# A decoder block on eight cores: order of the conditioning products, x's last tiles and the first feed-forward blocks

## What was changed

TensorE's conditioning products move from behind all 16 tiles of x to between tiles 11 and 12; feed-forward block 0 comes between tiles 13 and 14, block 1 behind tile 15; the broadcasts of row blocks 2 and 3 follow the two feed-forward blocks. ScalarE's and VectorE's programs are put in the same order: hT blocks 0 and 1 earlier, tiles 14 and 15 behind the first two gate products, hT blocks 2 and 3 behind those. Tiles 13 to 15 all use banks 4 and 5.

```diff
--- before.py
+++ after.py
@@ -153,14 +153,14 @@
 
 
 def x_banks(t, k):
-    return (t.ps[4], t.ps[5]) if k % 2 == 0 else (t.ps[0], t.ps[1])
+    return (t.ps[4], t.ps[5]) if k % 2 == 0 or k > 12 else (t.ps[0], t.ps[1])
 
 
 def pe_x_tile(pe, t, s, k):
     pe.wait_ge(s.xin[k % 4], 16 * (k // 4 + 1))
     for half in range(2):
         if k >= 2:
-            pe.wait_ge(s.x_act if half == 0 else s.x_dve, k - 1)
+            pe.wait_ge(s.x_act if half == 0 else s.x_dve, k if k > 12 else k - 1)
         for j in range(4):
             dc = half * 4 + j
             i = pe.transpose(out=x_banks(t, k)[half][:, j * 128:(j + 1) * 128], in_=t.xs[k % 4][:, dc * 128:(dc + 1) * 128],
@@ -854,7 +854,7 @@
 
 def pe_ffn_body(pe, t, s, i):
 
-    for tb in range(1, 4):
+    for tb in range(1 if i else 2, 4):
         pe_ffn_in(pe, t, s, i, tb)
     for g in range(4):
         for r in ROUNDS[g]:
@@ -899,13 +899,11 @@
 
     if i == 0:
         dve_x_block(dve, t, s, 2, 0)
-        dve_ffn_in(dve, t, s, 0, 0)
         dve_x_block(dve, t, s, 2, 1)
-        dve_ffn_in(dve, t, s, 0, 1)
+        dve_ffn_in(dve, t, s, 0, 2)
+        dve_ffn_in(dve, t, s, 0, 3)
         dve_x_block(dve, t, s, 3, 0)
-        dve_ffn_in(dve, t, s, 0, 2)
         dve_x_block(dve, t, s, 3, 1)
-        dve_ffn_in(dve, t, s, 0, 3)
     else:
         for n in range(8):
             dve_w_sums(dve, t, s, 2, 1, n)
@@ -941,13 +939,12 @@
 
     if i == 0:
         act_x_block(act, t, s, 2, 0)
-        act_ffn_in(act, t, s, 0, 0)
         act_x_block(act, t, s, 2, 1)
-        act_ffn_in(act, t, s, 0, 1)
+        act_ffn_in(act, t, s, 0, 2)
+        act_ffn_in(act, t, s, 0, 3)
+        act_x_rstd(act, t, s, 3)
         act_x_block(act, t, s, 3, 0)
-        act_ffn_in(act, t, s, 0, 2)
         act_x_block(act, t, s, 3, 1)
-        act_ffn_in(act, t, s, 0, 3)
     else:
         act_ffn_in(act, t, s, 2, 2)
         act_ffn_in(act, t, s, 2, 3)
@@ -1038,46 +1035,69 @@
 
 def pe_start(pe, t, s):
     pe.wait_ge(s.id32, 16)
-    for k in range(NT):
+    for k in range(12):
         pe_x_tile(pe, t, s, k)
-        if k in (5, 9, 13):
+        if k in (5, 9):
             pe_x_bcast(pe, t, s, k // 4 - 1)
+    pe_mod0(pe, t, s)
+    pe_x_tile(pe, t, s, 12)
+    pe_x_tile(pe, t, s, 13)
+    pe.wait_ge(s.x_act, 12)
+    pe.wait_ge(s.x_dve, 12)
+    pe_ffn_in(pe, t, s, 0, 0)
+    pe_x_bcast(pe, t, s, 2)
+    pe_x_tile(pe, t, s, 14)
+    pe_x_tile(pe, t, s, 15)
+    pe_ffn_in(pe, t, s, 0, 1)
     pe_x_bcast(pe, t, s, 3)
-    pe_mod0(pe, t, s)
-    pe_ffn_in(pe, t, s, 0, 0)
 
 
 def act_start(act, t, s):
-    for k in range(NT):
+    for k in range(13):
         act_x_tile(act, t, s, k)
         if k == 3:
             act.wait_ge(s.const0, 3 * 16)
             act.activation(out=t.c_bf[:, :], in_=t.c_sb[:, :], func=AF.Silu).then_inc(s.cact, 1)
-        if k in (6, 10, 14):
+        if k in (6, 10):
             act_x_rstd(act, t, s, k // 4 - 1)
-    act_x_rstd(act, t, s, 3)
     act.wait_ge(s.mod, 2)
     act_x_h(act, t, s, 0)
+    act_x_tile(act, t, s, 13)
     act_x_h(act, t, s, 1)
+    act_ffn_in(act, t, s, 0, 0)
+    act_ffn_in(act, t, s, 0, 1)
+    act_x_tile(act, t, s, 14)
+    act_x_rstd(act, t, s, 2)
+    act_x_tile(act, t, s, 15)
 
 
 def dve_start(dve, t, s):
     dve.memset(t.ones32[:, :], 1.0).then_inc(s.ones, 1)
     dve.memset(t.nhalf[:, :], -0.5).then_inc(s.ones, 1)
     dve.memset(t.eps[:, :], EPS).then_inc(s.ones, 1)
-    for k in range(NT):
+    for k in range(12):
         dve_x_tile(dve, t, s, k)
-        if k % 4 == 0 and k:
+        if k in (4, 8):
             dve_x_diag(dve, t, s, k // 4 - 1)
         if k % 4 == 3:
             dve_x_var(dve, t, s, k // 4)
         if 8 <= k:
             for dc in (2 * (k % 4), 2 * (k % 4) + 1):
-                dve_x_norm(dve, t, s, k // 4 - 2, dc)
-    dve_x_diag(dve, t, s, 3)
+                dve_x_norm(dve, t, s, 0, dc)
     dve_mod0(dve, t, s)
     dve_x_h(dve, t, s, 0)
+    for half in range(2):
+        dve_x_tile(dve, t, s, 12 + half)
+        for dc in range(4 * half, 4 * half + 4):
+            dve_x_norm(dve, t, s, 1, dc)
     dve_x_h(dve, t, s, 1)
+    dve_x_diag(dve, t, s, 2)
+    dve_ffn_in(dve, t, s, 0, 0)
+    dve_ffn_in(dve, t, s, 0, 1)
+    dve_x_tile(dve, t, s, 14)
+    dve_x_tile(dve, t, s, 15)
+    dve_x_var(dve, t, s, 3)
+    dve_x_diag(dve, t, s, 3)
```

## The computation

```python
c_act = jax.nn.silu(c)
mod = (c_act @ w_cond[l] + b_cond[l]).reshape(B, N_SUB, N_MOD, D)
h = modulate(x, g_norm[l, 0], mod[:, 0, 0], mod[:, 0, 1])   # rmsnorm(x, g) * (1 + scale) + shift
x = x + 0.5 * mod[:, 0, 2][:, None, :] * swiglu(h, w_ffn1_in[l], w_ffn1_out[l])
...
def swiglu(h, w_in, w_out):
    a, b = jnp.split(h @ w_in, 2, axis=-1)
    return (jax.nn.silu(a) * b) @ w_out
```

## The kernel as it stood

| | before |
|---|---|
| time, median of 3 runs | 2243.81 us (2241.34 to 2244.52) |
| profiled execution, its own time | 2241.76 us |
| its span, slowest core (6) | 2240.2 us |
| spans of the eight cores | 2226.8 to 2240.2 us |
| TensorE busy | 2115.6 us (94%) |
| VectorE / ScalarE / GpSimd busy | 1230.7 / 940.7 / 329.7 us |
| chain that ended last | TensorE 84%, VectorE 6%, DMA 4%, issue 3% |

### One profiled run, no edit

How to read it: one execution, slowest core, us unless ns; L and a number is a source line. 1 busy time by engine, 2 the same in 40 slices (tenths; PEclk the granted TensorE clock), 3 DMA queues, 4 the chain that set the end, 5 groups by cost and what they waited for, 6 DMA issues and landing times.

```text
span 2240.2 us, 37078 instructions; the slowest of 8 cores (2226.8 to 2240.2 us)
## 1 busy us (share of the span) xinstructions
PE 2115.6 (94%) x12053; PEld 1043.1 (47%) x12272; DVE 1230.7 (55%) x2134; ACT 940.7 (42%) x1403; POOL 329.7 (15%) x350
## 2 busy tenths in 40 slices
PE   4899999999999999989899999999999999999998
PEld 3444444444444444435565555544444444444444
DVE  2765666657466666664544444322223776677656
ACT  4531241445444454424567777611111551422432
POOL 1100100022012111122232222310001210000001
PEclk6899999999999999999999999999999999999999
DMA  9766756455016152421222220799985032323303
GB/s 220 109 74 91 94 76 95 57 80 108 8 41 104 41 97 48 78 61 26 31 30 33 34 33 21 123 234 245 226 240 128 1 47 38 57 40 51 43 10 151
DMA packets 201400, 186.43 MB, mean 83 GB/s; under 512 B 73528, under 2 KB 174904, under 8 KB 196608
## 3 DMA queue, kind: packets, MB, share of 16 engines
q0 software_dynamic: 124608, 85.01, 29.2%
q1 hardware_dynamic: 76608, 99.04, 15.2%
HBM read 231.27 MB, written 25.17 MB: 114 GB/s over the span
## 4 chain that ended last, share of the span: by engine, by line
PE 84%; DVE 6%; DMA 4%; issue 3%; ACT 1%; POOL 1%; DVEq 0%; ACTq 0%; SPq 0%; POOLq 0%
PE psum L670 21%; PE psum L845 12%; PE psum L1206 9%; PE psum L1915 5%; PE psum L1902 5%; PE psum L1689 5%; PE psum L1203 5%; PE psum L1638 4%; PE psum L1662 4%; PE psum L1931 2%; PE psum L1633 2%; PE psum L1966 2%; DMA xs<-x 2%; DMA wCf<-w_cond 1%; PE psum L417 1%
## 5 line engine op out<-in xcount | busy, mean ns | idle before, releaser
L845 PE MATMUL psum<-act,wB 128*128 128x512 bf16 x1376 | 314.2, 385 | 3.9 <-DVE xT L893 2.1
L893 DVE SCALAR_TENSOR_TENSOR xT<-psum,gatef,xT 128x512 f32<-128x512 f32 x256 | 190.6, 750 | 109.6 <-PE psum L845 97.5
L670 PE MATMUL psum<-hT,wU 128*128 128x512 bf16 x937 | 223.7, 379 | 1.5
L845 PEld LDWEIGHTS psum<-act,wB 128*128 128x128 bf16 x1408 | 138.5, 99 | 174.6 <-issue 20.1
L1751 ACT ACTIVATE d_P<-psum,abias 128x1024 bf16<-128x1024 f32 x200 | 192.2, 985 | 63.0 <-PE psum L1662 34.8
L1689 PE MATMUL psum<-d_V,d_P 128*128 128x129 bf16 x2176 | 177.0, 221 | 11.3 <-DVE d_oall L1788 10.5
L1689 PEld LDWEIGHTS psum<-d_V,d_P 128*128 128x128 bf16 x2176 | 139.9, 98 | 67.8 <-issue 34.2
L670 PE MATMUL psum<-hs,ws 128*128 128x512 bf16 x631 | 156.7, 379 | 0.5
L670 PEld LDWEIGHTS psum<-hT,wU 128*128 128x128 bf16 x960 | 93.3, 98 | 111.7 <-issue 0.8
L1353 DVE SCALAR_TENSOR_TENSOR r_R<-r_R,psum 128x512 f32<-128x512 f32 x120 | 82.1, 684 | 110.7 <-PE psum L1259 107.0
L1638 PE MATMUL psum<-hT,wB 128*128 128x512 bf16 x476 | 132.5, 379 | 10.8 <-DVE d_Q L1773 4.5
(11 more groups left out here) (199 smaller groups left out, 3384.6 us busy)
## 6 DMA issues: line engine op xcount, KB each, us to landing
m_g<-ret_sp SPq DMA_DIRECT2D x32, 1024.0 KB, 9.2
wU<-w_ffn_in POOLq DMA_DIRECT2D x44, 512.0 KB, 9.0
wCf<-w_cond POOLq DMA_DIRECT2D x14, 1024.0 KB, 16.3
wB<-w_ffn_out POOLq DMA_DIRECT2D x10, 1024.0 KB, 11.2
m_din<-diff_sp SPq DMA_DIRECT2D x12, 768.0 KB, 9.3
xs<-x SPq DMA_DIRECT2D x16, 512.0 KB, 11.2
ret_sp<-r_gst SPq DMA_DIRECT2D x16, 512.0 KB, 2.6
out<-ost SPq DMA_DIRECT2D x16, 512.0 KB, 2.7
```

Of the source, the lines that this page charges most:

```text
L670: m = pe.matmul(bank[:, :], lhsT=w[:, k, :], rhs=h[:, k, :], start=first and k == 0, stop=last and k == 3, skip_group_check=True)
L845: o = pe.matmul(po[:, :], lhsT=wo[:, k, dc * 128:(dc + 1) * 128], rhs=t.act[:, FT_PLACE[FT_OF[q][k]], tsl(tb)], start=(q, k) == terms[0], ...
L893: dve.scalar_tensor_tensor(out=t.xT[:, dc, tsl(tb)], in0=t.ps[OUT_BANK[i][m]][:, :], scalar=t.gatef[:, i * 8 + dc:i * 8 + dc + 1], in1=t.x ...
```

## Measured

Run time went up by 0.9%.

| | before | changed |
|---|---|---|
| median of all runs | 2244.7 us (19 runs) | 2281.69 us (19 runs) |
| counted runs, median | 2244.5 us (14 runs) | 2253.5 us (12 runs) |
| counted runs, mean | 2244.1 us | 2264.5 us |
| ratio of the counted runs, 95% interval | | 1.009 (1.0061 to 1.012) |
| profiled execution, its own time | 2241.76 us | 2252.68 us |

Not counted are the runs that the ratio leaves out as slow, in which one die was over 1% longer than the other at a lower clock, or which were over 1.5% above the fastest of their kernel.

The account below looks back on a forecast made before the run. TensorE was taken as the bound. Delays along VectorE's chain put the last gate product at 116.7 us instead of 108.1, a shift of 8.3 us kept to the end: 2252 us, range 2246 to 2258.

Parts of the forecast that it names:

- The start, bound by a load: First feed-forward block on TensorE: its second weight load lands at 72.1 us unmoved, so it starts at best 2.4 us earlier.
- The work moved behind the start: TensorE behind the first block's start: transposes of x's last two tiles and two broadcasts add 3.7 us, against 2.0 us old stall.
- The chain to hT block 2: VectorE's x blocks wait for tile 15's chain, 88.1 instead of 76.16 us; hT ready near 95.4 us, TensorE stalls 3 us.
- The stall before hT block 3: Fourth hT block, behind VectorE's two gate products, comes near 104.7 us against 103 for the third product block's end: 2.3 us more.
- The sum: VectorE's last gate product moves from 108.1 to 116.7 us; TensorE's third product of the first round waits for it: shift 8.3 us.
- Nothing behind gives it back: After the first round's third product: the 8.3 us shift stays to the end, since TensorE is the bound.
- the last step, from the shift to the time of all runs: Whole kernel: with the 8.3 us shift kept, 2252 us, range 2246 to 2258; slower 83%.

## Looking back

### Why the prediction held in its mechanism and missed in its range

The forecast was slower by 8 us, 2252 us with a range of 2246 to 2258 us. The mean of the twelve runs that the ratio takes came out at 2264.5 us against 2244.1 us, a ratio of 1.009 or 20 us. Of these, 8 us are the cost of the new order, as forecast; the other 12 us come from five of the twelve runs, which stood near 2281 us. Both kernels were timed together on three occasions, and these are the figures of the first.

**The main cause of the loss.** The mark used below is the third Strassen product of the first round, the first one that needs the last gate product of the four feed-forward blocks. Tiles 14 and 15 of x, and with them all that VectorE, ScalarE and GpSimd make of them, were put behind the first feed-forward block, and the making of hT blocks 2 and 3 behind two gate products each. So TensorE does work behind its start that it had done in idle time before, and the helpers come too late for it. From the first block to the third product of the first round the changed kernel takes 43.6 us against 34.2 us before (mean of the cores). With the two tiles alone put back ahead of the first block it took 38.9 us (2247.1 us in all); with the helpers' order of before as well, and only the conditioning products left early, 33.7 us (2242.8 us in all, not told from before: ratio 1.000, 0.9974 to 1.0026). So, put back in this order, 4.7 us belong to the place of the tiles and 5.2 us to the order of the helpers and the broadcasts that go with it. Of the tiles' share about half is TensorE's own: what it does between the first and the second block fell from 3.3 to 0.9 us, and its stall before the third block from 2.9 to 0.9 us (one core of each kernel). The shares are not independent: with the tiles left behind the first block and hT block 2 made early, 3.8 us of the 9.4 were gone.

**The start, bound by a load: held as a bound.** The prediction said that the first block can gain 2.4 us at most, because its second weight load lands at 72.1 us and does not move. In the changed kernel the first block waits for that load on the profiled core (8.8 us, start at 73.16 us against 74.50). On that core the gain was 1.3 us; in the mean of the cores the start came 1.0 us later. The landing varies by more than the gain: in the mean of the cores it was 72.3 us before, and 74.5, 74.2 and 72.4 us in three executions of the changed kernel, whose mean first block started at 75.0, 74.6 and 72.9 us against 73.9. So the 2.4 us are inside the scatter of the load; with one trace of the kernel before, whether the new order itself moved the landing is not shown.

**The work moved behind the start: held in size.** 3.7 us were predicted for two tiles and two broadcasts. On core 6 the first broadcast and the two tiles hold the second block up from 81.61 to 84.91 us, with 0.4 us of wait between the tiles, and the second broadcast takes from 91.82 to 92.68 us: 4.2 us. The second broadcast is a part of the sum but cost nothing by itself, since the products behind it were not released before 95.7 us.

**The chain to hT block 2: held.** It was put at 88.1 us and the stall at 3 us. VectorE began it at 87.88 us, behind tile 15, the variance, GpSimd's power and the diagonal tile, and TensorE waited 2.9 us. The wait of TensorE ended with a silu that ScalarE has behind hT block 2: the block was whole at 95.1 us (95.4 us predicted), the products began at 95.75 us. All that hT block 2 itself needs, the broadcast of its own rows, had been copied out by 84.25 us: only VectorE's place in its program kept it until 87.88. The Trainium skill ("PSUM — Partial Sum Buffer", section "Engine vs sequencer instructions") says that the queues of ScalarE, VectorE and GpSimd are strict FIFO, and this trace agrees: VectorE sits idle for 1.3 us before the diagonal tile with that block's work ready behind it.

**The stall before hT block 3: held, in two forms.** 2.3 us were predicted, though the two times given for it, 104.7 and 103 us, leave 1.7 us; the sum goes by VectorE's chain and does not use it. On core 7, where TensorE kept its full clock, block 3's products began 2.5 us behind the end of block 2's (107.99 us). On core 6 only 0.7 us of wait came, but there the granted clock fell to half about 1 us behind the 2.9 us stall and stayed there for 3.4 us (0.83 in the mean of 92 to 102 us, 1.00 before and after): the 16 matmuls from 95.75 us took 5.1 us in place of 3.5. The two come to the same, 2.5 us, because the helpers' chain sets when block 3 can start, and the slower matmuls only fill the wait. The Trainium skill ("TensorE: Matmul & The Clock Gate", section "Back-to-back issue gap") gives, for isolated matmuls of N columns, N / 1.2 ns between starts at the low level and N / 2.4 + 2.5 ns at the high one, 427 and 216 ns for 512 columns. This trace agrees, with eight matmuls in 1.73 us at full clock and in 3.4 us at half (core 7's first eight, 75.44 to 78.80 us). The same section of the Trainium skill puts a sustained stream of weight loads and matmuls at about 131 ns for 512 columns; here such a stream ran at 216 ns, and the measurement decides.

**The sum: held.** On core 6 the parts are 4.2 us of moved work with its small wait, 3.1 us before block 2, 2.5 us of half clock and wait up to block 3, 1.1 and 1.6 us of waits for gate products (gaps between matmuls here, a little longer than the waits listed), together 12.4 us. Against that go 2.3 us of stalls that the kernel before had there, 0.7 us of half clock less in the first block, and the start that is 1.3 us earlier: 8.1 us. The third product was put at 116.7 us and started at 116.49 us. That the start gained 1.3 us on this core and lost 1.0 us in the mean makes the shift 10.5 us in the mean.

**"Nothing behind gives it back": mostly held.** In the mean of the cores the first down products start 10.5 us later (166.8 against 156.3 us), the first projections after the feed-forward 7.2 us later, and the end comes 8.0 us later. Part of it is TensorE's wait for the later conditioning weights, 4.6 us against 6.3 in the mean; the rest was not followed. In the times of the runs all kernels with the conditioning products early stand some 2 us lower against before than their stretch says: 7.4 us for 9.7 (the changed kernel, second occasion), 2.1 for 4.7 (the two tiles put back), 3.7 for 5.6 (hT block 2 early), and 2.2 us faster where the stretch is 0.5 us shorter (the conditioning products alone). Why stays open.

**What failed: the last step, from the shift to the time of all runs.** The forecast added the shift to one level of time and put nothing for runs at a lower clock. The seven lower runs of the changed kernel have their median at 2252.3 us, which is the forecast, and 7.8 us above that of before. But five of its twelve runs in the ratio took about 2281 us. They alone raise the mean from 2252.4 to 2264.5 us and the ratio to 1.009. Their two or four slower cores stand in neighbouring pairs and show a mean granted clock lower by 0.014 or so. If the clock has only its two levels there, that is 0.028 of the span, about 63 us, more at half clock, in which half as much is done: some 32 us lost by this estimate, near the 29 us between the groups.

Whether these runs belong to the new order is open. Counting all runs between 2265 and 2300 us in the same way, the changed kernel had 6 of 19 on the first occasion and none of 20 on two others, the kernel before none of 19 and then 3 of 47, and the three kernels with parts of the change undone 3 of 35. So the 7 to 8 us, the same on three occasions, are shown to be the order of the start. The other 12 us of the first ratio come from a level that the kernel before and two of the other kernels have shown as well; no profile caught it, and whether the new order made it likelier on that first occasion stays open. That the kernel's own cost came out within 1 us of the forecast is partly luck: the delay at the third product was 10.5 us in the mean, 2 us more than forecast, and some 2 us of it were given back behind, where the forecast gave nothing back.

### What to carry to other kernels

Before work is put behind a product to let that product start earlier, find what releases the product: here a load that moves nowhere, so at most 2.4 us could be won and all moved work had to pay for itself. An engine that stands idle for 9 us before a load lands is the place for such work; moving two tiles behind that wait cost 4.7 us. Then follow the helpers in program order: a chain of small steps (a copy, a variance, a power, a diagonal tile) in front of work that does not need them delays it just as if it did.

### What the runs showed of the chip

- On core 6 of the changed kernel a stall of TensorE of 2.9 us was followed, about 1 us after its matmuls began again, by 3.4 us of half clock; on core 7 the same stall was not. All eight cores had the stall (2.90 or 2.91 us), and four of them (0, 1, 3 and 6) the half clock behind it. The time came out the same, since the next block's data was not ready sooner.
- The same loads, issued at the same time, landed at 72.3 us in the mean of the cores before and between 72.4 and 74.9 us in six executions of the changed kernel and of its variants, and from 71.5 to 77.8 us among cores of one execution. A start bound by such a load can't be forecast closer than a few microseconds.
- One program on eight cores had, beside its usual level, runs some 29 us longer with the clock lower on pairs of neighbouring cores; runs between 2265 and 2300 us were 6 of 19 on one occasion and none of 20 on two others.
